# Two layers on eight cores: places for raw weights, the order of the input stage's copies, and where the last output tiles are split

## The chip, the cores and the metric

The kernel runs as one program on the 8 cores of one Trainium2 chip. Each core computes its own 128 of the 1024 frames (and what they depend on), and the cores exchange nothing. The metric is the device time in microseconds of the slowest core. The engines of a core are TensorE (PE), VectorE (DVE), ScalarE (ACT), GpSimd (POOL) and SyncE (SP), which here only issues transfers.

## The reference

The reference runs two residual layers over 16 meta tokens and 1024 frames of width 1024.

```python
def _even_layer(h, ...):
    z = _rmsnorm(h, norm_g) @ w_in                      # 1024 x 3072
    q, k, v, g_sb, u, g_ssm = jnp.split(z, [...])
    y_sb = _stick_breaking(rms(q), rms(k), v) * silu(g_sb)
    y = gelu(_s5_scan(u, log_dt, a_re, a_im, b_re, b_im, c_re, c_im, d_skip))
    y = y * sigmoid(y @ w_glu + b_glu)
    return concat([y_sb, y * silu(g_ssm)]) @ w_out      # 1024 x 1024

def _odd_layer(h, ...):
    z = _rmsnorm(h, norm_g) @ w_in                      # 1024 x 2304
    q, k, v, gate = jnp.split(z, [...])
    o = _swa_with_sinks(rms(q), rms(k), v, sinks)       # window of two chunks of 64, plus meta tokens
    return (o * silu(gate)) @ w_out

def reference(x, meta_tokens, ...):
    h = concat([meta, x]); h = h + _even_layer(h, ...); h = h + _odd_layer(h, ...)
    return h[:, N_META:]
```

The S5 scan is a diagonal complex recurrence: each group of 16 channels of u drives 64 states through matrices B, is scanned over the positions, and read out through matrices C.

## The kernel before, in words

**Weight tiles.** Every weight matrix is cut into tiles of 128 output columns (1024 x 128, which is 128 x 1024 in memory, 512 KB). TILES lists all 50 in the order in which they are used: u0-3, gs0-3 (gate of the S5 half), gb0-3 (gate of the attention half), v, k, q, then eo0-7 (even output), and for the odd layer ok, ov, oq0-7, og0-7 (gate) and oo0-7 (output). A product is done in three passes, hi x hi, lo x hi and hi x lo, for its precision. So each tile goes through four steps:

1. *load* by SyncE into one of the raw places (`send_tiles`), which first waits until the tile that was in the place is split;
2. *round* by ScalarE (`round_tile`, L213): hi = round(raw), into one of the split places; it waits until the product of the tile that was in that split place has ended, and until the load has landed;
3. *rest* by VectorE or GpSimd (`rest_tile`, L220): lo = raw - hi;
4. *product* by TensorE (`tile_product`, L234, or `row_product`, L1770, in the odd layer), 24 matmuls a tile and stretch of columns.

Raw places: two (w_raw) up to eo2, then six (w_raw and four in x_ring). x_ring holds at first three pieces of x, from 0 on scratch of VectorE's turns, and later the matrices w1. Split places: three ("a") in the even layer; in the odd layer four more ("b") and two that take x1's memory once x1 is used up (SLOTS1 says which tile gets which).

**Input stage** (`input_stage`). TensorE's order is fixed: the twelve products of u, gs0-3, then gb0-3 with the transposes w1 between them, sixteen small products "v" (states driven by u) and four products "z". Its results go round eight PSUM banks; a product waits until the bank of the one eight before it is emptied. Each engine has its own fixed order of instructions. VectorE evacuates u (`keep_u`), splits tiles, computes the powers of the recurrence, turns the input matrices (`turn_inputs`, which end with `ba_ready`, for w1), scales the gates (`scale_gate`), turns the output matrices (`turn_outputs`, which end with `ca_ready`, for z), and copies z's inputs, out of memory that the v results will take (`bbd`, `bb_kept`: ScalarE's first v copy waits for it). ScalarE rounds tiles, applies SiLU to the gates, copies w1 and v out, and issues the saves of u to DRAM, from where GpSimd gathers it in another order (`move_u`, twice 8 transfers, the second after u3's save); the v products need all of the gather.

**Odd layer** (`odd_stage`). TensorE: even output tiles, k|v, q, the gates in four pairs, and between them the attention of four items of heads: score, exps on ScalarE, normalise on VectorE, turn (transposes), weigh. After `weigh(2)` come `begin_out(0)`, `weigh(3)`, `begin_out(1)` to `(3)`, each with a pair of output tiles and the first half of the heads, then `end_out(0)` to `(3)`. `begin_out(i)` waits for both tiles of its pair to be split. VectorE's function `rest_to(t)` splits all tiles up to t that are still open. `apply_gates(n)` multiplies gates and the weighed values of item n, `round_mix` and `mix_rest` split the result into hi and lo.

## Time and profile before

| | us |
|---|---|
| median of 3 runs (lowest, highest) | 445.01 (444.5, 478.72) |
| the profiled execution | 446.21 |
| its span, slowest core (core 2) | 444.5 |
| spans of the eight cores | 440.6 to 444.5 |
| TensorE busy | 392.5 (88%) |
| VectorE busy | 303.9 (68%) |
| ScalarE busy | 202.9 (46%) |

The profiled execution's own time is 1.7 us more than its span, which counts from the first to the last instruction of the core. The input stage runs to about 129 us; the odd layer starts at 337. In the rows, PEclk is the granted TensorE clock as a share of 2.4 GHz (0.50 is 1.2 GHz). A busy TensorE is not a fast one: at the lower clock the same matmuls are busy twice as long. A row of waits names the line that waited, the engine and line that released it, the sum, the count and the longest.

### The profile page before, as it was taken

Reading aid. Unit: us, or ns where it says so; the run is one execution under the profiler, and the core shown is the slowest. Engines: PE = TensorE matmul, PEld = TensorE weight load, DVE = VectorE, ACT = ScalarE, POOL = GpSimd, SP = SyncE. Lnnn points to the kernel's source line nnn. Section 1 sums busy time; section 2 is a strip of 40 time slices with the busy share of each in tenths; the row PEclk is TensorE's granted clock in tenths of the full one; section 3 lists DMA queues with packets and bytes.
Section 4 is the critical chain, followed back from the end, with each engine's and each line's share of the span. In section 5 each row is a group of like instructions: output and inputs, shape, how many; then the busy total and the mean of one; then the engine's idle time right before and its main releaser. Section 6 shows DMA issues by size and latency. Waiting matters only on the chain. (4 is left out here: it accounts for less than half of the span.)

```text
span 444.5 us, 7977 instructions; the slowest of 8 cores (440.6 to 444.5 us)
## 1 busy us (share of the span) xinstructions
PE 392.5 (88%) x3167; PEld 359.9 (81%) x3167; DVE 303.9 (68%) x681; ACT 202.9 (46%) x387; POOL 61.3 (14%) x57
## 2 busy tenths in 40 slices
PE   0799996786779999899999999999997998899677
PEld 0799996785779999899997697566697998889367
DVE  6866879679649999533432045899965567968790
ACT  5764602254560320332423145686745567757820
POOL 1000004300131050024520100121200340000000
PEclk9999999689699999899999999899996999899869
DMA  7997268962027230012300005071200455843031
GB/s 176 332 324 237 97 194 140 209 152 77 0 26 80 99 96 2 0 49 66 124 2 1 0 1 190 1 262 54 96 1 1 153 181 207 300 156 96 0 96 47
DMA packets 16853, 48.08 MB, mean 108 GB/s; under 512 B 5504, under 2 KB 6016, under 8 KB 16672
## 3 DMA queue, kind: packets, MB, share of 16 engines
q1 hardware_dynamic: 15472, 43.24, 31.8%
q0 software_dynamic: 768, 2.16, 3.2%
q10 hardware_dynamic: 576, 2.16, 1.6%
q8 instruction: 25, 0.41, 0.4%
q14 instruction: 12, 0.10, 0.1%
HBM read 43.69 MB, written 2.69 MB: 104 GB/s over the span
## 5 line engine op out<-in xcount | busy, mean ns | idle before, releaser
L234 PE MATMUL wide<-x_hi,w_hi_a 128*128 128x352 f32 (+1 forms) x224 | 72.5, 324 | 19.9 <-DVE w_lo_a L220 19.9
L234 PE MATMUL wide<-x_lo,w_hi_a 128*128 128x352 f32 (+1 forms) x224 | 70.8, 316 | 0.0
L234 PE MATMUL wide<-x_hi,w_lo_a 128*128 128x352 f32 (+1 forms) x224 | 70.6, 315 | 0.0
L234 PEld LDWEIGHTS wide<-x_hi,w_hi_a 128*128 128x128 f32 x224 | 44.4, 198 | 20.3 <-issue 13.9
L220 POOL TENSOR_TENSOR w_lo_a<-w_raw,w_hi_a 128x1024 fp32r<-128x1024 f32 x13 | 33.7, 2595 | 118.2 <-ACT w_hi_a L213 118.2
L213 ACT ACTIVATE w_hi_a<-w_raw 128x1024 fp32r<-128x1024 f32 x32 | 33.4, 1051 | 32.5 <-PE bank L234 14.3
L234 PEld LDWEIGHTS wide<-x_lo,w_hi_a 128*128 128x128 f32 x224 | 44.5, 199 | 0.0
L234 PEld LDWEIGHTS wide<-x_hi,w_lo_a 128*128 128x128 f32 x224 | 44.4, 198 | 0.0
L1036 PE MATMUL wide<-w_hi_a,x_hi 128*128 128x256 f32 (+1 forms) x104 | 30.2, 290 | 4.5 <-PEq L441 2.5
L1036 PE MATMUL wide<-w_lo_a,x_hi 128*128 128x256 f32 (+1 forms) x104 | 30.1, 289 | 0.0
L1036 PE MATMUL wide<-w_hi_a,x_lo 128*128 128x256 f32 (+1 forms) x104 | 29.8, 287 | 0.0
L220 DVE TENSOR_TENSOR w_lo_a<-w_raw,w_hi_a 128x1024 fp32r<-128x1024 f32 x19 | 23.2, 1220 | 9.4 <-ACT w_hi_a L213 9.4
L1153 DVE TENSOR_TENSOR k_or_s<-wide,inverse_root 128x352 f32<-128x352 f32 x10 | 5.1, 523 | 33.0 <-PE wide L234 33.0
L1553 DVE TENSOR_TENSOR_SCAN stick<-stick,zero 128x896 f32<-128x896 f32 (+2 forms) x12 | 25.7, 2142 | 0.0
L1374 PE MATMUL wide<-k_or_s,ca 128*128 128x512 f32 (+2 forms) x48 | 23.7, 618 | 0.0
L1036 PEld LDWEIGHTS wide<-w_hi_a,x_hi 128*128 128x128 f32 (+1 forms) x104 | 19.6, 189 | 4.9 <-issue 2.7
L234 PE MATMUL bank<-x_hi,w_hi_a 128*128 128x352 f32 (+1 forms) x64 | 20.7, 323 | 2.1 <-DVE w_lo_a L220 2.1
L1153 DVE TENSOR_TENSOR k_or_s<-k_or_s,s_rows 128x848 f32<-128x848 f32 (+6 forms) x28 | 20.6, 734 | 1.0
L234 PE MATMUL bank<-x_lo,w_hi_a 128*128 128x352 f32 (+1 forms) x64 | 20.2, 316 | 0.0
L234 PE MATMUL bank<-x_hi,w_lo_a 128*128 128x352 f32 (+1 forms) x64 | 20.2, 315 | 0.0
L1036 PEld LDWEIGHTS wide<-w_hi_a,x_lo 128*128 128x128 f32 (+1 forms) x104 | 19.8, 191 | 0.1
L1036 PEld LDWEIGHTS wide<-w_lo_a,x_hi 128*128 128x128 f32 (+1 forms) x104 | 19.6, 189 | 0.0
(378 smaller groups left out, 1047.0 us busy)
## 6 DMA issues: line engine op xcount, KB each, us to landing
w_raw<-w_even SPq DMA_DIRECT2D x24, 512.0 KB, 4.2
x_ring<-w_odd SPq DMA_DIRECT2D x12, 512.0 KB, 3.9
ca<-x_rows SPq DMA_DIRECT2D x8, 512.0 KB, 10.7
w_raw<-w_odd SPq DMA_DIRECT2D x6, 512.0 KB, 3.9
x_ring<-wo_odd SPq DMA_DIRECT2D x5, 512.0 KB, 4.4
x_ring<-x_cols SPq DMA_DIRECT2D x3, 704.0 KB, 10.3
k_or_s<-x_cols SPq DMA_DIRECT2D x3, 704.0 KB, 13.3
w_raw<-wo_even SPq DMA_DIRECT2D x4, 512.0 KB, 5.5
```

The lines of the kernel that those rows point to most:

```text
L213: act.activation(m.split[m.split_of[i]][0], m.stage[m.stage_of[i]], ACT.Copy).then_inc(m.w_hi, 1)
L220: eng.tensor_tensor(lo, m.stage[m.stage_of[i]], hi.bitcast(F32), ALU.subtract).then_inc(lo_done(m, i)[0], 1)
L234: ins = nc.tensor.matmul(out, w[:, k], x[:, k, cols], start=(k == 0 and n == 0), stop=(k == KD - 1 and n == 2))
L1036: last = nc.tensor.matmul(out, x[:, k, cols], w[:, 0:2, k, :], start=(k == 0 and j == 0), stop=(k == KD - 1 and j == 2))
L1153: return dve.tensor_tensor(o, x, y, op)
L1374: nc.tensor.matmul(z[:, c], qd[:, i, :], m.kT[:, i // 3, c], start=True, stop=True, skip_group_check=True)
L1553: return dve.tensor_tensor_scan(back, back, zero.broadcast_to((P, n)), first, ALU.mult, ALU.add)
```

## The change

It does four things. (1) gs0, gs1, gb0 and gb1 are loaded into two places in x_ring (places 4 and 5, free when x_lo of the third piece is done) instead of w_raw's. SyncE asks for gs0 and gs1 before B, C and the last rows of x. (2) gs3 is rounded and split one step sooner, ahead of the turn of the input matrices, and each later tile of the stage one gate sooner too. (3) VectorE copies z's inputs ahead of the last two turns of output matrices instead of behind them. (4) In the odd layer there are six "b" split places instead of four, so nine beside x1's, and VectorE's rests of oo0 to oo5 are spread over its work between the items of heads; oo6 and oo7 are split behind the last rest of the mix, and ScalarE rounds oo7 behind round_mix(1).

```diff
--- before.py
+++ after.py
@@ -79,8 +79,8 @@
 
 SLOTS0 = [0, 1, 2, 0] + [1, 2, 0, 1] + [2, 0, 1, 2] + [0, 1, 2, 0, 1, 2] + [0, 1, 2, 0] + [1, 2]
 NSTAGE = (2, 6)
-NSPLIT = (3, 7)
-SLOTS1 = [0, 1, 2, 3, 4, 5, 6, 0] + [3, 4] + [5, 6, 0, 1, 3, 4] * 3 + [5, 6, 0, 1, 7, 8]
+NSPLIT = (3, 9)
+SLOTS1 = [0, 1, 2, 3, 4, 5, 6, 7] + [3, 4] + [5, 6, 7, 8, 0, 1, 3, 4] * 2 + [5, 6, 7, 8, 0, 1, 9, 10]
 NREADY = 3
 PARAMS = dict(ev=KD, od=KD, evq=1, evk=1, odq=1, odk=1, bglu=4, sinks=NH1, halo=1, ar=G2, ai=G2, ldt=G2)
 
@@ -179,6 +179,8 @@
 
     first = NT0 + NREADY
     m.stage_of = [i % NSTAGE[0] if i < first else (i - first + NSTAGE[0]) % NSTAGE[1] for i in range(len(TILES))]
+    for name, slot in (("gs0", 4), ("gs1", 5), ("gb0", 4), ("gb1", 5)):
+        m.stage_of[TILE[name]] = slot
     m.split_of = [(SLOTS0 + SLOTS1)[i] for i in range(len(TILES))]
     m.stage_prev, m.split_prev = ([max((t for t in range(i) if of[t] == of[i]), default=None) for i in range(len(TILES))]
                                   for of in (m.stage_of, m.split_of))
@@ -468,11 +470,12 @@
             send_tiles(m, sp, 4)
             row(4)
             row(5)
+            sp.wait_ge(x_lo_done, NPIECE // 2)
+            send_tiles(m, sp, 6)
             sp.dma_start(braw, a["b_states"]).then_inc(b_loaded, 16)
             sp.dma_start(craw, a["c_states"]).then_inc(c_loaded, 16)
             sp.dma_start(dcol[0:GC], a["d_cols"]).then_inc(d_loaded, 16)
 
-            send_tiles(m, sp, 5)
             for t in range(6, NBLK):
                 row(t)
             send_tiles(m, sp, last_tile + 2)
@@ -588,13 +591,15 @@
                     _, t, c = key
                     if t == NU and c == 0:
                         round_tile(m, act, TILE["gs2"])
+                    if t == NU and c == 1:
+                        round_tile(m, act, TILE["gs3"])
                     if c == NCHUNK - 1:
                         ring.wait_emptied(act, n)
                         act.dma_start(u_dram[t], uT[t % NU]).then_inc(u_saved[t], 16)
                 elif key[0] in ("gs", "gb"):
                     g, i = (4, key[1]) if key[0] == "gs" else (0, key[1])
-                    if TILE["gs0"] + 3 + (i if g else i + 4) <= TILE["v1"]:
-                        round_tile(m, act, TILE["gs0"] + 3 + (i if g else i + 4))
+                    if TILE["gs0"] + 4 + (i if g else i + 4) <= TILE["v1"]:
+                        round_tile(m, act, TILE["gs0"] + 4 + (i if g else i + 4))
                     ring.wait_emptied(act, n)
                     act.activation(m.mix[:, g + i, :], m.mix[:, g + i, :], ACT.Silu)
                 elif key[0] == "w1":
@@ -877,26 +882,31 @@
             keep_u(3, 1)
             rest_tile(m, dve, TILE["gs2"])
             keep_u(3, 2)
+            rest_tile(m, dve, TILE["gs3"])
             turn_inputs(2, 3)
             turn_inputs(5, 2)
             dve.nop().then_inc(ba_ready, 1)
+            def keep_inputs():
+                for r in range(2):
+                    dve.wait_ge(u_saved[r + 1], 16)
+                    c.link(dve.memset(bbd[r], 0.0))
+                    for e in range(2):
+                        half = slice(NST * e, NST * e + NST)
+                        ins = dve.tensor_copy(bbd[r][half, :, ODD * e:ODD * e + GC], bb[r][half])
+                ins.then_inc(bb_kept, 1)
+
             gates = [("gs", i) for i in range(4)] + [("gb", i) for i in range(4)]
             for i, key in enumerate(gates):
-                rest = TILE["gs0"] + 3 + i
+                rest = TILE["gs0"] + 4 + i
                 scale_gate(key)
                 if rest <= TILE["v1"]:
                     rest_tile(m, dve, rest)
                 if i == 1:
                     dve.wait_ge(c_copied, 2)
+                if i == 5:
+                    keep_inputs()
                 if i % 2:
                     turn_outputs(i, 2)
-            for r in range(2):
-                dve.wait_ge(u_saved[r + 1], 16)
-                c.link(dve.memset(bbd[r], 0.0))
-                for e in range(2):
-                    half = slice(NST * e, NST * e + NST)
-                    ins = dve.tensor_copy(bbd[r][half, :, ODD * e:ODD * e + GC], bb[r][half])
-            ins.then_inc(bb_kept, 1)
             dve.nop().then_inc(ca_ready, 1)
             dve.wait_ge(u_moved, 16 * 2 * TC)
             dve.tensor_copy(m.uq, m.uj[:, :, NCH - NYC:NCH]).then_inc(uq_done, 1)
@@ -2020,8 +2030,9 @@
             round_mix(0)
             pair_round(act, "oo", 2)
             gates.wait_filled(act, gate_index["og", 1])
-            pair_round(act, "oo", 3)
+            round_tile(m, act, TILE["oo6"])
             round_mix(1)
+            round_tile(m, act, TILE["oo7"])
             for i in range(NPR):
                 if outs.by[i] == "act":
                     outs.wait_filled(act, i)
@@ -2196,6 +2207,7 @@
             normalise(1)
             split_probs(0)
             maxima(2)
+            rest_to(TILE["oo1"])
             normalise(2)
             maxima(3)
             take_gates(0)
@@ -2203,15 +2215,17 @@
             take_gates(1)
             normalise(3)
             split_probs(2)
+            rest_to(TILE["oo2"])
             apply_gates(0)
             apply_gates(1)
             mix_rest(0)
             split_probs(3)
+            rest_to(TILE["oo3"])
             apply_gates(2)
-            rest_to(TILE["oo6"])
+            rest_to(TILE["oo5"])
             apply_gates(3)
+            mix_rest(1)
             rest_to(TILE["oo7"])
-            mix_rest(1)
             for i in range(NPR):
                 if outs.by[i] == "dve":
                     outs.wait_filled(dve, i)
```

VectorE in the input stage, the end of the turn of the input matrices and the first two gates. `mix<-` is a scaled gate, `w_lo_a<-` the rest of a tile, k_or_s and x_ring the turn. Before:

```order
L689 TENSOR_TENSOR x_ring<-k_or_s,a_powers 128x512
L689 TENSOR_TENSOR k_or_s<-k_or_s,a_powers 128x16x32
L689 TENSOR_TENSOR x_ring<-k_or_s,a_powers 128x512
L689 TENSOR_TENSOR k_or_s<-k_or_s,x_ring 128x16x32 x2
L689 TENSOR_TENSOR mix<-bank,inverse_root 128x208
L220 TENSOR_TENSOR w_lo_a<-w_raw,w_hi_a 128x1024
L689 TENSOR_TENSOR mix<-wide,inverse_root 128x208
```

In the changed kernel, the place ahead of the turn, behind the evacuation of u3's last part:

```order
L694 TENSOR_TENSOR s_rows<-bank,inverse_root 128x40x8
L694 TENSOR_TENSOR s_rows<-bank,inverse_root 128x2x8 x2
L222 TENSOR_TENSOR w_lo_a<-w_raw,w_hi_a 128x1024
L694 TENSOR_TENSOR k_or_s<-k_or_s,a_powers 128x16x48
L694 TENSOR_TENSOR x_ring<-k_or_s,a_powers 128x768
```

The rest of gs3 stood behind the turn and the first gate; now it stands ahead of the turn, and behind the first gate stands that of gb0, which comes from x_ring.

ScalarE in the same place: `u_reorder<-` is a save of u, `mix<-mix` the SiLU of a gate. Before:

```order
L593 DMA u_reorder<-uT 128x1056
L213 ACTIVATE w_hi_a<-w_raw 128x1024
L593 DMA u_reorder<-s_rows 128x1056
L213 ACTIVATE w_hi_a<-w_raw 128x1024
L599 ACT_TABLE_LOAD
L599 ACTIVATE mix<-mix 128x208
L213 ACTIVATE w_hi_a<-w_raw 128x1024
L599 ACTIVATE mix<-mix 128x208
```

In the changed kernel:

```order
L598 DMA u_reorder<-uT 128x1056
L215 ACTIVATE w_hi_a<-w_raw 128x1024 x2
L598 DMA u_reorder<-s_rows 128x1056
L215 ACTIVATE w_hi_a<-x_ring 128x1024
L604 ACT_TABLE_LOAD
L604 ACTIVATE mix<-mix 128x208
L215 ACTIVATE w_hi_a<-x_ring 128x1024
L604 ACTIVATE mix<-mix 128x208
```

The rounding of gs3 is now ahead of u3's save (s_rows); each later rounding is that of the next tile.

VectorE at the end of the odd layer, from the first gating. `split_mix<-` splits the turned probabilities, `mix<-mix,bank` is apply_gates, `w_lo_b`, `w_lo_a` and `split_x` are rests of output tiles. Before:

```order
L2185 TENSOR_TENSOR mix<-mix,bank 64x512 x2
L2190 TENSOR_TENSOR mix_lo<-mix,mix_hi 128x512
L2171 TENSOR_TENSOR split_mix<-wide,split_mix 128x512
L2171 TENSOR_TENSOR split_mix<-wide,split_mix 80x512
L2185 TENSOR_TENSOR mix<-mix,bank 64x512
L220 TENSOR_TENSOR w_lo_b<-w_raw,w_hi_b 128x1024
L220 TENSOR_TENSOR w_lo_b<-x_ring,w_hi_b 128x1024 x3
L220 TENSOR_TENSOR w_lo_a<-x_ring,w_hi_a 128x1024
L220 TENSOR_TENSOR w_lo_a<-w_raw,w_hi_a 128x1024
L220 TENSOR_TENSOR split_x<-w_raw,split_x 128x1024
L2185 TENSOR_TENSOR mix<-mix,bank 64x512
L220 TENSOR_TENSOR split_x<-x_ring,split_x 128x1024
```

In the changed kernel:

```order
L222 TENSOR_TENSOR w_lo_b<-x_ring,w_hi_b 128x1024
L2196 TENSOR_TENSOR mix<-mix,bank 64x512 x2
L2201 TENSOR_TENSOR mix_lo<-mix,mix_hi 128x512
L2182 TENSOR_TENSOR split_mix<-wide,split_mix 128x512
L2182 TENSOR_TENSOR split_mix<-wide,split_mix 80x512
L222 TENSOR_TENSOR w_lo_b<-x_ring,w_hi_b 128x1024
L2196 TENSOR_TENSOR mix<-mix,bank 64x512
L222 TENSOR_TENSOR w_lo_a<-x_ring,w_hi_a 128x1024
L222 TENSOR_TENSOR w_lo_a<-w_raw,w_hi_a 128x1024
L2196 TENSOR_TENSOR mix<-mix,bank 64x512
L2201 TENSOR_TENSOR mix_lo<-mix,mix_hi 128x512
L222 TENSOR_TENSOR split_x<-w_raw,split_x 128x1024
```

Of the block of seven rests behind apply_gates(2), two (oo0, oo1) went ahead of the third item's normalisation, one (oo2) ahead of the first gating, one (oo3) behind the last split of probabilities, two (oo4, oo5) stayed, and oo6 joined oo7 behind the mix.

## Rows read from the trace of the kernel before

**Rows 1.** The page's first line: span, and the range over the cores.
```profile
span 444.5 us, 7977 instructions; the slowest of 8 cores (440.6 to 444.5 us)
```

**Rows 2.** Waits of TensorE, 60 to 130 us: us in total, times, longest.
```profile
PE wide L234 <- DVE w_lo_a L220: 6.1, 1, 6.1
PE bank L668 <- ACT k_or_s L608: 5.2, 1, 5.2
...
PE bank L234 <- DVE w_lo_a L220: 2.1, 1, 2.1
```

**Rows 3.** Stretches of the input stage: us, busy and instructions by engine, clock, DMA.
```profile
66.00:73.60 7.60, 7.59 (x68) 7.41 (x67) 6.84 (x10) 3.01 (x3) 4.85 (x8) 1.00 0.64 82
68.70:113.40 44.70, 30.55 (x260) 29.25 (x259) 37.43 (x58) 15.06 (x24) 6.88 (x13) 0.87 0.67 143
79.70:84.70 5.00, 4.98 (x23) 4.98 (x24) 4.96 (x8) 0.56 (x2) 1.29 (x3) 0.50 1.06 135
114.00:120.00 6.00, 6.00 (x65) 6.00 (x66) 4.46 (x31) 4.27 (x14) 0.00 (x0) 0.60 0.00 0
```

**Rows 4.** VectorE in order: start us, us, what, [idle before <-who ended it].
```profile
68.73 0.95 DVE L689 TENSOR_TENSOR k_or_s<-k_or_s,a_powers 128x768 f32<-128x768 f32 x1
...
76.72 1.29 DVE L689 TENSOR_TENSOR k_or_s<-k_or_s,x_ring 128x512 f32<-128x512 f32 x2
...
78.45 1.22 DVE L220 TENSOR_TENSOR w_lo_a<-w_raw,w_hi_a 128x1024 fp32r<-128x1024 f32 x1
...
89.40 1.22 DVE L220 TENSOR_TENSOR w_lo_a<-w_raw,w_hi_a 128x1024 fp32r<-128x1024 f32 x1 [4.11 <-ACT w_hi_a L213]
...
106.53 0.68 DVE L689 TENSOR_TENSOR ca<-ca,a_powers 128x512 f32<-128x512 f32 x1
...
110.58 0.70 DVE L895 MEMSET s_rows<- 128x768 f32 x1 [0.23 <-DVE ca L689]
...
112.84 0.59 DVE L898 COPY uT<-k_or_s 64x256 f32<-64x256 f32 x2
```

**Rows 5.** ScalarE in order, the input stage.
```profile
69.29 1.06 ACT L213 ACTIVATE w_hi_a<-w_raw 128x1024 fp32r<-128x1024 f32 x1 [2.62 <-DVE s_rows L689]
...
88.32 1.06 ACT L213 ACTIVATE w_hi_a<-w_raw 128x1024 fp32r<-128x1024 f32 x1 [7.96 <-DMA w_raw<-w_even]
...
113.46 0.39 ACT L608 ACTIVATE k_or_s<-bank 128x264 f32<-128x264 f32 x1 [5.64 <-DVE uT L898]
```

**Rows 6.** GpSimd in order: the second gather of u.
```profile
83.41 4.17 POOL L506 DMA_DIRECT2D v_or_u<-u_reorder  x8 [12.00 <-DMA u_reorder<-s_rows]
```

**Rows 7.** VectorE in order, the end of the odd layer.
```profile
408.82 0.16 DVE L2161 TENSOR_TENSOR den<-den,sink_exp 128x4 f32<-128x4 f32 x1 [2.00 <-ACT sink_exp L1984]
...
418.11 1.39 DVE L2185 TENSOR_TENSOR mix<-mix,bank 64x512 f32<-64x512 f32 x2 [1.49 <-ACT mix L2018]
...
422.60 1.21 DVE L220 TENSOR_TENSOR w_lo_b<-w_raw,w_hi_b 128x1024 fp32r<-128x1024 f32 x1
```

**Rows 8.** ScalarE in order, the end of the odd layer.
```profile
427.29 1.06 ACT L213 ACTIVATE split_x<-w_raw 128x1024 fp32r<-128x1024 f32 x1 [5.23 <-DMA w_raw<-wo_odd]
```

**Rows 9.** Chain of work that ended last, its end: start us, us, what.
```profile
425.05 2.90 PE wide L1770 x12
427.95 0.85 PE wide L1894 x4
428.80 1.74 PE bank L1862 x6
430.54 1.42 PE wide L1770 x12
...
436.13 5.65 PE wide L1770 x48
```

**Rows 10.** Waits of TensorE near the end: the profiled core 2, then core 0.
```profile
PE wide L1770 <- DVE w_lo_b L220: 3.5, 1, 3.5
...
PE wide L1770 <- DVE w_lo_b L220: 4.5, 1, 4.5
```

## The prediction, before the changed kernel was run

> **What bounds the kernel now.** I read the page first, then TensorE's waits and the stretches with their clock, then the timelines of VectorE, ScalarE and GpSimd around each long wait, then the chain that ended last. The span is 444.5 us on the slowest of cores that all end between 440.6 and 444.5 us [rows 1]. TensorE is what all stages wait for, except at the places where it stands idle, and the change works on two of them.
>
> The first is the input stage. TensorE waits 6.1 us for a w_lo split of VectorE, 2.1 us for another, and 5.2 us for ScalarE before the second half of the "v" products [rows 2]. The reader is to see what VectorE did in the 6.1 us: from 68.73 us to 78.01 us it turned the input matrices, and the split that gs3's product waits for came only at 78.45 [rows 4], though ScalarE had rounded gs3 from 69.29 on [rows 5]. Later VectorE itself idles 4.11 us at 89.40, because ScalarE sat 7.96 us waiting for the load of gb1, which found its place free only when gs3's split was done [rows 4, 5]. In 68.70 to 113.40 VectorE is busy 37.43 of 44.70 us [rows 3]: it is the stage's limit, with some 7 us of holes. The stretch ends with VectorE's copies of the z inputs, done at 112.84 + 0.59 = 113.43, and ScalarE's first v copy starts right there, at 113.46, after 5.64 us of waiting [rows 4, 5].
>
> The second is the tail. TensorE idles 3.5 us on this core, 4.5 us on core 0 [rows 10], until VectorE has split the first two output tiles: they stand in a block of seven behind apply_gates(2), of which the first starts at 422.60 [rows 7]. From 425.05 the output products follow almost without a hole to the end at 441.8 [rows 9].
>
> **The input stage, part by part.** *Loads.* gs0, gs1, gb0, gb1 get places of their own, so gs3 can be loaded when u3 is split, gb0 when gs0 is, gb1 when gs1 is, gb2 after gs2, gb3 after gs3. All these loads are asked for by 71 us. The two loads that move ahead of B, C and three rows of x make those about a microsecond later; nothing in the trace waits for them, so I cost them at nothing. The same 16 transfers run as before, in the same total.
>
> *gs3.* Its rounding waits for gs0's product (it takes gs0's split place). From 66.00 to 73.60, 68 matmuls took 7.59 us [rows 3], 0.112 us each and 2.7 us for a product of 24. The wait began at 73.6, so gs1 ended at 70.9 and gs0 at 68.2. Rounding takes 1.06 us [rows 5], so it is done near 69.3; VectorE, free at 68.73, waits 0.6 us and splits by 70.4. TensorE no longer stops at 73.6, and runs gs3 to 76.3. Queued behind ScalarE's wait is the save of u3, 0.4 us later than before; who waits for it is GpSimd's second gather (below).
>
> *What is late next.* gb0. VectorE turns the input matrices (9.3 us) first, scales gs0, and splits gb0 by 70.4 + 9.3 + 0.3 + 1.2 = 81.2. TensorE idles from 76.3 to 81.2. So the idle time is mostly moved, not removed, and what counts is VectorE's chain: the 4.11 us at 89.40 and its like are gone, as gb1, gb2 and gb3 are in place when wanted. It now ends at 68.7 + 0.6 + 37.4 + about 1.5 for two short waits on roundings = 108.2 instead of 113.4.
>
> *z's inputs ahead.* The copies (from 110.58 to 113.43, 2.85 us) go ahead of the turn of outputs 5 and 6. The v copies then no longer wait for them, but for ScalarE's own order: it must first see gb2 scaled, which is one turn (106.53 to 110.35, 3.8 us) and one scaling before the end, at 104.1; then come two silus and four w1 copies, some 2.7 us. The first v copy starts near 107, against 113.46: **6.4 us earlier**. From there the rest of the stage (v, z, two barriers) is as long as before.
>
> *Clock.* This is the unknown. The granted clock was 0.50 in 79.70 to 84.70, after the idle 6.1 us, and 0.60 in 114 to 120, after the idle 5.2 us; there 65 matmuls took 6.00 us [rows 3]: 0.74 us for a v product of eight, so 0.89 at 0.50 (1.2 GHz) and 0.44 at 1.00 (2.4 GHz). The change leaves TensorE idle from 76.3 to 81.2 and from about 98 (its banks are full) to 104.1. If the low level falls on all the v products still open at 104.1, they take 14 x 0.89 = 12.5 us, to 116.6 against about 120: 3.5 us gained. If all run at 2.4 GHz, the last eight take 3.6 instead of about 6: 6.4 + 2.5, some 9.0 gained. I take 6.5, the same mix as before, as the idle time before them is about as long as it was.
>
> **The tail.** Two splits (oo0, oo1) of 1.2 us, pipelined some 2.3 together, move into the 2.00 us in which VectorE waits before 408.82: 0.3 us is added there at most. One moves into the 1.49 us before 418.11: nothing [rows 7]. One goes behind split_probs(3), where only apply_gates(2) waits. So TensorE starts its output products when weigh(2) ends, 3.5 us (here) or 4.5 us (core 0) sooner [rows 10]. The places of oo6 and oo7 come free at 409, so ScalarE's 5.23 us of waiting for a load [rows 8] goes. What is late next is oo7, rounded only after round_mix(1). Here, with the low clock as before, begin_out(0) runs from 421.5 for 2.90 + 0.85 and weigh(3) for some 1.9 [rows 9], to 427.2. Then come the gating (one half of the 1.39 of [rows 7]), its rounding (0.6, half a tile) and, on VectorE, the rest of the mix and the splits of oo6 and oo7 (0.6 + 1.15 + 1.15): begin_out(3) starts near 431.4, and 431.4 + 1.42 + 0.43 + 5.65 = 438.9 against 441.8 [rows 9], 2.9 us. On core 0, with its wait of 4.5, the same steps give about 4. I take **3.5**; ends 2.5 and 4.5.
>
> The nine split places of the odd layer allow roundings to go further ahead, but ScalarE's order is the same until the last pair, and the trace shows no wait of it for a product there: nothing.
>
> **A rule against it.** The hole of 3.5 us follows a stretch in which TensorE worked in short pieces, with a wait of VectorE and ScalarE between them [rows 7], and the first 12 output matmuls take 2.90 us where later ones take 1.42 [rows 9]. The Trainium skill, "TensorE: Matmul & The Clock Gate", section "A second HAM failure mode: psum-queue depth-cycling", says that short idles between groups, repeated often enough, make the clock swing by themselves. By it the low level stays in the tail though the long hole goes, and the tail gives 2.5 instead of 3.5.
>
> **Sum.** The profiled execution took 446.2 us: 446.2 - 6.5 - 3.5 = 436.2. It lies 1.2 above the median of 445.0, so the forecast is **435.0 us**. The border of "faster" (2%, about what a measurement can tell from no change) is 436.1.
>
> **Rivals.**
> 1. *The clock takes it back* (both new idle stretches end in the low level during the v products, and the tail keeps it): 3.5 + 2.5 = 6.0 us, 439. For it: both stretches after idle time above were low. Against: before, the same number of low stretches is already paid. Chance 0.26.
> 2. *Only one part pays*, because the next stage turns out to wait for something that did not move: the input's 6.5 or the tail's 3.5 alone, 438.5 to 441.5. For it: nothing in the trace; each stage starts at a barrier. 0.1.
> 3. *Both at their upper ends*: 9.0 + 4.5, 431.5. 0.09.
> 4. *Slower: the gather of u comes too late.* The second gather waited 12.00 us for u3's save [rows 6], as the first gather filled the transfer engines; now gb2's and gb3's loads compete in the same microseconds. It has time until 104 before v is held. From landing to the stage's end is v and z, about 18 us, so the change breaks even when it lands at 115 and gives 450.5 us when it lands at 120. Against: it is issued from 83.41 on, in 4.17 us, and no v product waits for it now; the loads in competition are the same number, only earlier. 0.03. The Trainium skill, "DMA: Bandwidth & Descriptors", section "Issuing engines are not separate DMA queues", says that transfers from all issuing engines share the same 16 engines and interleave; ScalarE's 7.96 us for gb1 beside the gather agrees.
> 5. *It does nothing*, as VectorE's order hides a wait I missed: 445. 0.03.
>
> **How the numbers follow.** The forecast has the other 0.49, with a range of its own of 433 to 437. Range 431.5 to 440.5: it takes in the lower and upper ends of the clock and leaves out most of rivals 4 and 5 and half of 2. Faster by over 2%: nearly all of rival 3, 0.43 of the forecast's 0.49, and a little of rival 1: 0.54. Slower by over 2% would need 454: 0.02. Within 2%: 0.44.
>
> **What would show it.** Right: no wait of 6 us before gs3 and none of VectorE over 1.5 us up to its last turn; TensorE's first long wait in the stage before gb0, 4 to 5 us; the first v copy of ScalarE near 107; in the tail no idle time over 1.5 us after weigh(2), and a hole of up to 2.5 us before begin_out(3). Wrong: the loads of gb2 or gb3 landing after 88, a v product that waits for the gather, a clock of 0.5 over the whole of v.

## The result, and the profile after

The changed kernel took **438.7 us** (median of 4 runs, 438.45 to 438.76) against 445.07 beside it: a ratio of 0.986, 95% interval 0.9845 to 0.9872, or 6.3 us (5.7 to 6.9). The forecast was 435.0 with a range of 431.5 to 440.5. The direction and the range held; the gain was 6.3 where 10 were forecast, and faster by over 2%, to which the forecast had given 0.54, did not come: it is 1.4%. (In some executions of any of these kernels two or more cores of a die run at a lower clock for long; the ratios leave out those that this made clearly slower, and for two experiments too few others were left for a ratio, so they are read by the six undisturbed cores of their profile.)

The span of the profiled execution is 437.0 us, against 444.5 [rows 1], and the slowest core is now core 1. The page's first line, then the view of the cores (span, mean granted TensorE clock), of which four stand here:

```profile
span 437.0 us, 7974 instructions; the slowest of 8 cores (431.9 to 437.0 us)
```

```profile
core 0: 433.9 us, clock 0.965
core 1: 437.0 us, clock 0.957
core 2: 431.9 us, clock 0.964
core 3: 435.8 us, clock 0.957
```

Cores 0, 2, 4 and 6 end before their neighbours 1, 3, 5 and 7; the tail will show 1.4 us of it.

**Input stage.** TensorE's waits from 60 to 130 us on core 1 (total, times, longest), to set beside [rows 2]:

```profile
PE wide L673 <- DVE mix L694: 5.5, 1, 5.5
PE wide L236 <- DVE w_lo_a L222: 5.2, 1, 5.2
```

The waits of 6.1 and 2.1 us for splits have become one of 5.2 us, and it stands before gb0. The wait for ScalarE's copies of v is gone; in its place is one of 5.5 us before the third v product, ended by VectorE. VectorE and then ScalarE in order, to set beside [rows 4, 5]:

```profile
68.89 1.23 DVE L222 TENSOR_TENSOR w_lo_a<-w_raw,w_hi_a 128x1024 fp32r<-128x1024 f32 x1 [0.54 <-ACT w_hi_a L215]
70.03 0.95 DVE L694 TENSOR_TENSOR k_or_s<-k_or_s,a_powers 128x768 f32<-128x768 f32 x1
...
79.75 1.22 DVE L222 TENSOR_TENSOR w_lo_a<-x_ring,w_hi_a 128x1024 fp32r<-128x1024 f32 x1
...
93.86 1.23 DVE L222 TENSOR_TENSOR w_lo_a<-w_raw,w_hi_a 128x1024 fp32r<-128x1024 f32 x1 [0.51 <-ACT w_hi_a L215]
...
96.48 1.23 DVE L222 TENSOR_TENSOR w_lo_a<-w_raw,w_hi_a 128x1024 fp32r<-128x1024 f32 x1 [1.11 <-ACT w_hi_a L215]
97.82 0.70 DVE L892 MEMSET s_rows<- 128x768 f32 x1
...
104.56 0.66 DVE L694 TENSOR_TENSOR mix<-wide,inverse_root 128x208 f32<-128x208 f32 x2
...
108.27 0.68 DVE L694 TENSOR_TENSOR ca<-ca,s_query 128x512 f32<-128x512 f32 x1
```

```profile
92.77 1.06 ACT L215 ACTIVATE w_hi_a<-w_raw 128x1024 fp32r<-128x1024 f32 x1 [4.35 <-DMA w_raw<-w_even]
...
104.97 0.38 ACT L604 ACTIVATE mix<-mix 128x208 f32<-128x208 f32 x1 [7.28 <-DVE mix L694]
...
107.43 0.41 ACT L613 ACTIVATE k_or_s<-bank 128x264 f32<-128x264 f32 x1
```

gs3 is split at 68.89, ahead of the turn, and from there to the last turn (over at 108.95) VectorE never waits more than 1.11 us on this core, and never more than 1.56 on any (core 4). The copies stand at 97.82. gb2 is scaled at 104.56: TensorE, with its eight banks full, and ScalarE (7.28 us idle) both wait for that. The first v copy is at 107.43, against 113.46 [rows 5]. One wait was not foreseen, ScalarE's 4.35 us for the load of v0, and it costs VectorE only 0.51. The loads of gb2 and gb3 land at 76.3 and 84.8 us (87.3 at the latest, on core 6), so that sign of being wrong stayed away.

The clock over the v products (stretch; busy and instructions of PE, PEld, DVE, ACT, POOL; PEclk; DMA share; GB/s):

```profile
98.00:105.00 7.00, 1.60 (x21) 1.18 (x19) 6.60 (x14) 0.03 (x1) 0.00 (x0) 0.94 0.01 3
105.00:111.00 6.00, 5.92 (x54) 5.83 (x56) 5.65 (x18) 5.02 (x14) 0.00 (x0) 0.50 0.01 3
111.00:116.00 5.00, 5.00 (x78) 5.00 (x75) 3.28 (x21) 3.23 (x9) 1.43 (x1) 1.00 0.00 0
```

**Tail.** Waits of TensorE from 400 us on core 1 [rows 10], then the end of the chain that ended last [rows 9], on core 1 and on core 4:

```profile
PE wide L1780 <- DVE split_x L222: 2.3, 1, 2.3
```

```profile
423.83 1.15 DVE split_x L222
...
425.07 2.90 PE wide L1780 x12
427.96 0.72 PE wide L1904 x4
428.69 5.68 PE wide L1780 x48
```

```profile
423.90 1.06 PE wide L1780 x9
424.95 0.44 PE wide L1904 x4
425.40 5.68 PE wide L1780 x48
```

The hole of 3.5 to 4.5 us is gone; what is left is 2.3 us before `begin_out(3)`, ended by VectorE's split of oo7 (`split_x`). Behind it core 1 takes 2.90 us for twelve output matmuls and 0.72 for four additions of the residual; core 4 had the same hole and shows 1.06 for the nine that fall into the stretch, and 0.44. The clock of these stretches tells why, core 1 first, then core 4 (columns as above):

```profile
425.00:428.00 3.00, 2.93 (x14) 2.96 (x15) 0.00 (x0) 0.00 (x0) 0.00 (x0) 0.50 0.02 5
```

```profile
423.30:426.30 3.00, 2.99 (x26) 3.00 (x27) 0.00 (x0) 0.00 (x0) 0.00 (x0) 1.00 0.00 0
```

ScalarE's last wait before the output is now one for VectorE's gating, where it had been one for a load [rows 8]:

```profile
421.34 0.63 ACT L2013 ACTIVATE mix_hi<-mix 128x512 fp32r<-128x512 f32 x1 [3.82 <-DVE mix L2196]
```

**The stages, core by core.** Three marks were read from each core's rows: ScalarE's first v copy, the end of the last z product, and the stretch from the end of weigh(1) to the core's end (the tail). Medians over eight cores, us:

| | first v copy | last z product | tail | time |
|---|---|---|---|---|
| before | 110.6 | 124.4 | 28.8 | 445.07 |
| after | 106.9 | 119.8 | 25.0 on cores 0, 2, 4, 6; 26.4 on 1, 3, 5, 7 | 438.7 |

How far such a median may be trusted is seen from five profiles with the same input stage (after, e1, e6, e9 and e10 below): 119.8, 120.0, 119.8, 120.7 and 120.7.

From the last z product to the end of weigh(1) it is 288.6 us before and 289.0 after (medians): the gain was made at the two places and nowhere else.

### The profile page after: what moved, and what is told of

Read it like the earlier page. It is cut to its first block and busy times, and to the rows that moved or that the text cites. A ratio compares the mean times of both kernels' runs of the same rounds, so it can differ in the third digit from the quotient of the medians.

```text
span 437.0 us, 7974 instructions; the slowest of 8 cores (431.9 to 437.0 us)
## 1 busy us (share of the span) xinstructions
PE 391.8 (90%) x3167; PEld 360.5 (82%) x3167; DVE 305.3 (70%) x681; ACT 203.0 (46%) x387; POOL 60.1 (14%) x57
## 5 line engine op out<-in xcount | busy, mean ns | idle before, releaser
L222 POOL TENSOR_TENSOR w_lo_a<-w_raw,w_hi_a 128x1024 fp32r<-128x1024 f32 x13 | 32.5, 2504 | 120.5 <-ACT w_hi_a L215 120.5
L215 ACT ACTIVATE w_hi_a<-w_raw 128x1024 fp32r<-128x1024 f32 x25 | 26.1, 1051 | 22.4 <-PE bank L236 16.1
L222 DVE TENSOR_TENSOR w_lo_b<-x_ring,w_hi_b 128x1024 fp32r<-128x1024 f32 x16 | 19.2, 1218 | 0.5 <-ACT w_hi_b L215 0.4
L509 POOL DMA_DIRECT2D v_or_u<-u_reorder x16 | 9.0, 571 | 76.3 <-DMA u_reorder<-uT 62.8
## 6 DMA issues: line engine op xcount, KB each, us to landing
k_or_s<-x_cols SPq DMA_DIRECT2D x3, 704.0 KB, 12.4
```

The source lines that it names most:

```text
L215: act.activation(m.split[m.split_of[i]][0], m.stage[m.stage_of[i]], ACT.Copy).then_inc(m.w_hi, 1)
L222: eng.tensor_tensor(lo, m.stage[m.stage_of[i]], hi.bitcast(F32), ALU.subtract).then_inc(lo_done(m, i)[0], 1)
L509: pool.dma_start(m.uj[GC * j:GC * j + GC, 8 * t0:8 * t1, :], u_dram[t0:t1].rearrange("t (g c) j s -> j c (t g) s", c=GC)[j]).then_inc(u_mo ...
```

## The experiments

My theory: the input stage pays what VectorE's and ScalarE's first v copy gain, the tail what VectorE's block of splits had held up, both corrected by where TensorE's clock is low. The rivals: only one part pays; the clock takes the gain back whatever is done.

### Each part alone

`e1_input_only` leaves the odd layer as before (NSPLIT, SLOTS1, rests and roundings), `e2_tail_only` leaves the input stage as before.

> The input stage's three changes alone (places, gs3 and what follows split one step sooner, z's inputs copied ahead); the odd layer as before. My theory now: the stage ends where VectorE's chain and then the v and z products end, and the profile after shows it ending 4 to 5 us sooner on most cores, not 6.5, because the profiled core of before was later than its neighbours by 2.5 us there. So: 4.0 to 4.8 us faster than before (440.5), the stage's end near 120, the rest unchanged. Rival (the two parts lean on each other, or the next stage gives it back): under 3 us. By the prediction's own term: 6.5.

> The odd layer's changes alone; the input stage as before. Prediction's term: 3.5 (ends 2.5 and 4.5), or 2.5 if the low clock stays in the tail. The profile after shows the stretch from the last product of attention's second item to the end shorter by 3.6 us on the cores whose tail ran at the full clock and by 2.3 us on those that had it low for 3.4 us; the slowest core sets the time. So: 2.3 to 3.0 faster (442 to 442.7), with the low clock in some cores' tails. Rival, the parts are not additive: under 1.5. With the input part apart, the two should add up to the 6.3 measured for both.

e1: ratio 0.9896 (0.9872 to 0.992), which is 4.6 us of 445.07 (3.6 to 5.7; times given "by the ratio" below are worked out like this). First v copy 106.4, last z product 120.0, tail 28.8. e2: 0.9918 (0.9889 to 0.9946), 3.6 us faster (2.4 to 4.9), more than the 2.3 to 3.0 expected. Last z product 124.8, tail 25.0 on all eight cores: the low clock that I had expected in some tails was behind the hole on none.

Both parts pay, and "only one part pays" falls. They add to 8.2 us, where both together gave 6.3; with their intervals the two numbers can just meet, so the difference itself is not certain. The trace has a place for most of it: in e2 no core was at 1.2 GHz behind the hole, in the changed kernel four of eight were, and there the tail is 26.4 instead of 25.0. The low clock stood elsewhere in e2, ahead of the hole, as TensorE's row on core 5 shows against the stretch behind it:

```profile
419.00:422.40 3.40, 3.40 (x13) 2.39 (x12) 2.70 (x5) 3.17 (x4) 0.00 (x0) 0.50 0.00 0
429.00:435.00 6.00, 4.75 (x41) 4.78 (x42) 1.15 (x2) 0.39 (x1) 0.00 (x0) 1.00 0.01 3
```

There it costs nothing: TensorE is 0.8 us later with `begin_out(2)`, its wait for VectorE is 1.5 instead of 2.3, and `begin_out(3)` starts 14.6 us after weigh(1) either way.

### The two halves of the input part

`e3_input_copies_last` is e1 with z's inputs copied at the end of VectorE's order, as before; `e4_copies_ahead_only` is the kernel before with these copies ahead:

```diff
...
+                if i == 5:
+                    keep_inputs()
                 if i % 2:
                     turn_outputs(i, 2)
-            for r in range(2):
-                dve.wait_ge(u_saved[r + 1], 16)
...
-            ins.then_inc(bb_kept, 1)
```

> The places and the sooner splits of the input stage, but z's inputs copied at the end of VectorE's order as before; odd layer as before. VectorE's chain ends at the same time as in the kernel with the copies ahead (109), and the first v copy waits for that end, 1.6 us later than the 107.4 it had. TensorE can start its v products 2.8 us sooner (gb2 is scaled at 101.7 instead of 104.6), but stands with full banks. Theory (VectorE's chain is what counts, the copies' place only shifts who waits): 3.0 to 4.0 us faster than before. Rival, the copies ahead carry most of the gain (the forecast's 6.4 came through them): under 1.5 us faster.

> Only z's inputs copied ahead; places, splits and odd layer as before. VectorE's chain has the same work and the same holes, so it ends when it did, at 110.9 on a typical core; gb2 is scaled 2.8 us later, the first v copy comes 1.5 to 2 us sooner. Theory: 0 to 1.5 us faster. Rival (copies ahead carry the gain): 3 us or more. Third case: slower by 1 to 2 us, if v's products, now started later, end the stage.

e3: ratio 0.9926 (0.9908 to 0.9944), 3.3 us faster; first v copy 108.5, last z product 121.8. e4: first v copy 108.0, last z product 121.1, 3.3 us sooner than before, by six cores. e3 went as the theory had it. For e4 I had said 0 to 1.5 us, or 3 if the copies ahead carry the gain: it is 3.3, yet the copies do not carry it alone, as e3 shows. VectorE's chain ends about where it did (before with the copies, at 110.5 on core 1; here with the last turn, at 110.9), but it is not what the stage waits for. The last turn and the first v copy on core 1 of e4, then the first v copy on core 1 of e3:

```profile
110.20 0.68 DVE L689 TENSOR_TENSOR ca<-ca,s_query 128x512 f32<-128x512 f32 x1
```

```profile
108.22 0.41 ACT L608 ACTIVATE k_or_s<-bank 128x264 f32<-128x264 f32 x1
```

```profile
108.27 0.39 ACT L613 ACTIVATE k_or_s<-bank 128x264 f32<-128x264 f32 x1 [4.50 <-DVE uT L904]
```

In e4 the first v copy no longer waits for VectorE's end and comes 2.6 us sooner. On every undisturbed core of the kernels so far the last z product ends 12.4 to 14.2 us behind that copy, and the medians are 13.7 before, 13.8 after, and 13.0 to 13.7 in e1 to e4. So the first v copy is a mark that the stage goes by. Before and in e3 VectorE's end holds it (4.50 us of waiting for its copies on core 1 of e3), in after, e1 and e4 the scaling of gb2, which also lets TensorE go on. Each half moves it 2.1 to 2.6 us, both 3.7 to 4.2. Within the first half, the places for the loads and the sooner splits were not run apart.

### What holds v now

`e5_gates_ahead` is the changed kernel with two scalings moved:

```diff
-                scale_gate(key)
+                if i < 6:
+                    scale_gate(key)
...
                 if i == 5:
+                    scale_gate(gates[6])
+                    scale_gate(gates[7])
                     keep_inputs()
```

> The changed kernel, and VectorE scales gb2 and gb3 (both products are done by 97.6) ahead of z's copies and of the turn of outputs 5 and 6, not behind them. Theory: the 5.0 to 5.5 us for which TensorE stands idle before its third v product, and ScalarE before its second silu to last, hang on these two scalings alone. Then the first v copy comes near 101.4 instead of 107.4, v ends near 108, z starts when VectorE's chain ends (109), and the stage ends 4 to 5 us sooner, near 115.5 on a typical core; the time is 434 to 435. Rival (the transfers of u or the clock hold v instead): under 2 us sooner.

Ratio 0.9779 (0.968 to 0.9877), a wide interval, as one of its four executions took 438.62 us and the others 432.92 to 434.14; median 433.9 us, where the changed kernel has 438.7. ScalarE on core 0 and TensorE's waits on the same core:

```profile
97.90 0.38 ACT L604 ACTIVATE mix<-mix 128x208 f32<-128x208 f32 x1 [0.34 <-DVE mix L694]
...
101.15 0.39 ACT L613 ACTIVATE k_or_s<-bank 128x264 f32<-128x264 f32 x1 [0.65 <-DVE uT L895]
```

```profile
PE wide L236 <- DVE w_lo_a L222: 5.2, 1, 5.2
PE bank L685 <- issue: 3.2, 1, 3.2
```

The first v copy comes at 100.9 (median), the wait before the third v product is gone, and the last z product ends at 116.2. Now z waits 3.2 us for VectorE's last turn ("issue" here: it ended at 108.84 and z starts at 109.0), so the mark no longer holds: from first v copy to last z product it is 15.0 us on four cores and 16.7 on the four (1, 2, 3 and 5) on which the clock was low for 3.4 us in z. Only now does VectorE's chain set the end of the stage. Of the 4.8 us, 3.6 are the stage, and the rest is the tail, which was 25.0 on all eight cores; nothing in this edit reaches the tail, and no run shows why none of them was low there.

### The clock over v

`e8_filled_before_v` gives TensorE 46 products (NFILL) with unused results right before its first v product, so that the idle time of 5.0 to 5.5 us before the third is filled:

```diff
                     b = ring.bank(n)
+                    if g2 == 0:
+                        for j in range(NFILL):
+                            nc.tensor.matmul(b[:, 0:NQ], m.split[0][0][:, j % KD], m.xhi[:, j % KD, Q0:Q0 + NQ],
+                                             start=True, stop=True)
```

> The changed kernel, and TensorE does 46 extra products of 208 columns (results unused, 5.1 us) right before its first v product, where it stands idle for 5.0 to 5.5 us a little later. All that VectorE and ScalarE wait for stays. Theory (the low clock over the v products follows from the idle time ahead of it): the 3.4 or 6.8 us at 1.2 GHz from 102 on go, v's products from the third on take 1.5 to 2.7 us less, the stage ends near 118 on a typical core, the time is 436 to 437.5. Rival (the low stretch comes anyway, 24 us after the one at 78): the stretch stays, no change or slightly slower.

Ratio 0.978 (0.975 to 0.981), 435.3 us by the ratio. The v products from the third to the last, then z, on core 1 of the changed kernel and of e8:

```profile
105.10:114.50 9.40, 9.40 (x114) 9.28 (x115) 8.64 (x38) 7.76 (x21) 0.00 (x0) 0.69 0.01 2
114.50:121.40 6.90, 6.90 (x65) 6.68 (x62) 0.18 (x1) 3.92 (x7) 3.51 (x1) 1.00 0.01 2
```

```profile
104.90:112.00 7.10, 6.84 (x115) 6.62 (x116) 6.64 (x25) 6.98 (x21) 0.00 (x0) 1.00 0.02 5
112.00:118.90 6.90, 6.90 (x64) 6.64 (x61) 2.24 (x13) 3.91 (x7) 3.51 (x1) 1.00 0.00 0
```

The same v products (114 and 115 matmuls in the rows) take 7.1 us at full clock and 9.4 at a mean of 0.69. In e8 no core of eight was low between its third v product and the end of z; in the changed kernel all were, for 2.7 to 5.9 us. From the third v product to the last z product it is 14.0 us on all eight cores, where the changed kernel has 14.8 to 16.4 (median 16.1), and the last z product is at 117.8 instead of 119.8: the low clock behind the idle time cost some 2 us, and they can be bought back with useless work. The rest of e8's 3.4 us is the tail: 25.0 to 25.1 on all cores, none low behind the hole, 1.4 less than on the slow half of the changed kernel's cores. That part can't be put down to the added products: e5's tails are the same without them.

`e12_gb0_between_turns` asks the opposite, whether the 5.2 us of idle time before gb0 cost anything:

```diff
             turn_inputs(2, 3)
+            rest_tile(m, dve, TILE["gb0"])
             turn_inputs(5, 2)
...
-                if rest <= TILE["v1"]:
+                if TILE["gb0"] < rest <= TILE["v1"]:
```

> The changed kernel, with gb0 split between the two turns of input matrices instead of behind both. TensorE's wait of 5.2 us before gb0 falls to about 1 us, and 1 to 2 us come back before w1 and gb1. Theory (idle time that VectorE's chain covers costs nothing): the stage ends where it did, 119.3 to 121.4, time 438 to 439. Rival (the 6.8 us at the low clock from 78 on, which follow this wait, cost the stage something): the low stretch there is gone or shorter and the stage ends 1 us or more sooner.

```profile
PE wide L673 <- DVE mix L694: 5.0, 1, 5.0
...
PE bank L236 <- DVE w_lo_a L222: 2.0, 1, 2.0
...
PE wide L236 <- DVE w_lo_a L222: 1.0, 1, 1.0
```

```profile
82.00:89.80 7.80, 6.86 (x34) 6.86 (x35) 7.73 (x12) 2.55 (x4) 4.17 (x8) 0.56 0.64 109
```

The wait before gb0 fell from 5.2 to 1.0 us and came back as 2.0, 1.1 and 0.9; the low stretch stayed, a little later (0.56 in 82 to 89.8), 6.8 us long on five of the six undisturbed cores and 3.4 on core 4. The last z product is at 120.8 on these six, at the upper end of the kernels that have this stage unchanged (119.8 to 120.7), and not sooner. That idle time is covered: it is about as long as the one before v, and so is the low stretch behind it, but VectorE sets the pace there, not TensorE. The low stretch itself was not taken away here, so its own price is shown only as far as VectorE's rows do: between 79.75 and 92.98 VectorE waits for nothing.

### The tail

`e9_seven_places` takes back NSPLIT and SLOTS1 alone.

> The changed kernel with the seven split places of before in the odd layer (and the old assignment), the splits spread out as in the change. Prediction's term for the nine places: nothing. Then the stretch from the end of weigh(1) to the end stays 25.0 us (26.4 where the low clock falls behind the hole), the middle stays at 288 to 289 us, and the time at 438 to 439. Rival (the spread splits need the two more places, as roundings would wait for products): the tail is longer by 1 us or more.

Ratio 0.9873 (0.9846 to 0.99), the changed kernel's is 0.9859. Tail 26.5 on seven cores (all low behind the hole), 25.0 on one. The two more places do nothing that can be seen, as forecast.

`e6_last_pair_on_pool` gives the last pair's splits to GpSimd, `e10_one_on_pool` only oo6:

```diff
-        m.lo_by += ["pool" if i < NT0 + NREADY else "dve" for i in range(NT0, len(TILES))]
+        m.lo_by += ["pool" if i < NT0 + NREADY or i >= TILE["oo6"] else "dve" for i in range(NT0, len(TILES))]
...
             round_tile(m, act, TILE["oo6"])
+            round_tile(m, act, TILE["oo7"])
             round_mix(1)
-            round_tile(m, act, TILE["oo7"])
```

In e10 the test is `i == TILE["oo6"]`, and `rest_to(TILE["oo7"])` stands ahead of `mix_rest(1)`.

> The changed kernel, with oo6 and oo7 split by GpSimd (2.5 us each) instead of VectorE, and oo7 rounded ahead of round_mix(1). Theory: the hole before begin_out(3) is VectorE's queue (its splits of oo6 and oo7 come last, until 14.6 us after weigh(1)), so it goes: from the end of weigh(1) to the end 22.7 to 23.5 us instead of 25.0, and on cores that have the low clock right behind the hole 23 to 24.5 instead of 26.4. 1.5 to 3 us faster than the changed kernel, 435.5 to 437. Rival: GpSimd slows VectorE down beside it, or its 5 us for two tiles end no sooner: no gain.

> The changed kernel, with oo6 alone split by GpSimd, which took 5.24 us for it beside a working VectorE, and oo7, rounded ahead of round_mix(1), split by VectorE before mix_rest(1). Theory (the hole before begin_out(3) is the queue of splits): oo6 is done 12.3 us after the end of weigh(1), oo7 at 12.2; TensorE is done with begin_out(2) at 12.3, so the hole all but goes and the tail takes 22.8 to 23.3 us, where no low clock falls in it; with 3.4 us of it, up to 24.6. The time is 436.5 to 437.5. Rival (with TensorE busy without a hole the low clock comes all the same, later, where TensorE sets the end): tail 24.5 or more on most cores, no gain.

e6: ratio 0.9876 (0.9837 to 0.9916), tail 25.6 to 28.4. The rival was right in that there is no gain; but it is GpSimd that takes longer, and VectorE's two splits do not. What a split of GpSimd takes in the changed kernel (the page's costliest groups: count, busy, mean ns, idle before), then GpSimd in e6, core 1:

```profile
L222 POOL TENSOR_TENSOR w_lo_a<-w_raw,w_hi_a 128x1024 fp32r<-128x1024 f32 x13 | 32.5, 2504 | 120.5 <-ACT w_hi_a L215 120.5
```

```profile
415.48 5.24 POOL L222 TENSOR_TENSOR split_x<-w_raw,split_x 128x1024 fp32r<-128x1024 f32 x1 [60.46 <-ACT split_x L215]
420.68 2.79 POOL L222 TENSOR_TENSOR split_x<-x_ring,split_x 128x1024 fp32r<-128x1024 f32 x1
```

A mean of 2.50 us has become 5.24 for the first. VectorE's two splits beside it end at 418.5 undisturbed (1.21 each), and GpSimd is done 2.2 us behind them. The hole grew to 2.9 us on six cores (2.2 on the other two), and on three of the six 6.8 us of low clock stood around its end.

e10: ratio 0.9833 (0.98 to 0.9866), 437.6 us by the ratio (its own median is 438.1), 1.1 less than the changed kernel, though the intervals overlap; the tail shows it better, 24.0 on all eight cores, with a hole of 1.2 on six of them. VectorE and GpSimd on core 1:

```profile
418.44 1.21 DVE L222 TENSOR_TENSOR w_lo_a<-w_raw,w_hi_a 128x1024 fp32r<-128x1024 f32 x1
...
420.39 2.58 DVE L222 TENSOR_TENSOR split_x<-x_ring,split_x 128x1024 fp32r<-128x1024 f32 x1
```

```profile
416.65 5.24 POOL L222 TENSOR_TENSOR split_x<-w_raw,split_x 128x1024 fp32r<-128x1024 f32 x1 [60.47 <-ACT split_x L215]
```

Now the waiting goes both ways: GpSimd ends at 421.89, 2.3 us behind VectorE's pair of splits, and VectorE's split of oo7, begun at 420.39, takes 2.58 us, to 1.1 us behind GpSimd's end. By these times the two do not split side by side in either kernel. The Trainium skill, "SBUF — State Buffer", section "SBUF: two separate sides", says that a VectorE operation with two SBUF inputs and a GpSimd one that reads SBUF exclude each other for a whole instruction, and that the one that starts first goes first. These rows agree with the first half (5.24 and 2.58 us instead of 2.50 and 1.21) and not with the second: GpSimd's split is recorded from 416.65 on, yet VectorE's splits from 417.30 and 418.44 ran undisturbed and GpSimd ended 2.3 us behind them. The expected 12.3 for both splits became 13.5 by it, and the tail 24.0 instead of 22.8 to 23.3. The rival (low clock where TensorE sets the end) did not come: six cores had none from weigh(1) to the end, two only ahead of where the hole had been.

### Together

`e7_both` is e5 and e6. `e13_combined` is e5 with e10's tail and 28 products with unused results before z:

```diff
                     pe.wait_ge(bb_kept, 1)
+                    ring.wait_free(pe, n)
+                    if q == 0:
+                        for j in range(28):
+                            nc.tensor.matmul(ring.bank(n)[:, 0:NQ], m.split[0][0][:, j % KD], m.xhi[:, j % KD, Q0:Q0 + NQ],
+                                             start=True, stop=True)
                     pe.wait_ge(ca_ready, 1)
-                    ring.wait_free(pe, n)
```

> The last two edits together. They lie 290 us apart with barriers between, so their gains add: about 430 us (6 to 8 less than the changed kernel), if each pays as expected. Rival (a gain at one place is taken back by where the low clock falls later): 433 or more.

> Gates scaled ahead of the copies, oo6 split by GpSimd and oo7 ahead of mix_rest(1), and 28 extra products of 208 columns (results unused, 3.1 us) in the 3.3 us for which TensorE otherwise waits for VectorE's last turn before the z products. Theory: the first brings the stage's end to 116, the third takes away the low clock that fell on the z products of four cores (stage's end 115.8 on all, the latest no longer 117.8), the second makes the tail 24.0 us. Sum from the profile of the kernel with the gates ahead, 433.9 median: 1.0 for the tail and up to 1 for the slowest core's stage, so 431.5 to 433. Rival (the low clock moves to another stretch in which TensorE sets the end): 434 or more.

e7: ratio 0.9802 (0.972 to 0.9883), no better than e5 alone and far from the 430 us expected. The last z product is at 116.7 (116.2 in e5), the tail 25.6 to 27.2: what e6 was to add, it did not have. e13: ratio **0.9692** (0.9675 to 0.9709), median **431.1 us** (430.94 to 431.44), 13.7 us below before and 7.6 below the changed kernel, a little under the 431.5 to 433 expected. First v copy 99.7, last z product 115.0, no core low over v or z, tail 24.0 on all. The z products take 7.2 us on all eight cores, where e5 has 8.8 on four of them. The 28 products before z were not run alone, and this profile was 1.2 us ahead of e5's at the first v copy already, so what they bring by themselves is shown only as these 1.6 us on half the cores. On core 1 the filled stretch, then z:

```profile
107.00:110.20 3.20, 3.20 (x29) 3.13 (x28) 3.02 (x5) 0.39 (x1) 3.14 (x1) 1.00 0.00 0
110.20:117.40 7.20, 7.20 (x65) 6.93 (x64) 5.22 (x31) 3.52 (x6) 0.39 (x1) 1.00 0.01 2
```

## Why the prediction was right or wrong

**Input stage: mechanism right, size off.** Its steps came as said, or nearly: gs3 split ahead of the turn; the first long wait before gb0 (5.2 us, a little over the "4 to 5" forecast); no wait of VectorE over 1.5 us from there to its last turn (1.11; 1.56 on core 4); its chain ending at 108.9 (108.2); TensorE idle from 99.6 to 105.1 with full banks (98 to 104.1); first v copy 107.4 on the slowest core, 106.9 in the middle ("near 107"); v and z as long behind it as before (13.8 and 13.7 us). Off is the term "6.4 us earlier", which measured 3.7 in the middle. It was read as 107 against 113.46, and 113.46 was the profiled core's own: the other seven have 110.1 to 111.4. That core came to this stage a microsecond later than the rest, and its VectorE then waited 4.11, 0.50 and 1.62 us where core 0's waited 3.66 and 0.95. The two slowest cores compared (127.1 against 121.4) give 5.7, a typical core 4.6, e1 4.6. The excess of one core was counted as gain, and the forecast then took off another 1.2 us, as the profile before lay that much above its median; the one after lies at its median. It is not that this core is a slow one: in e2, which has the same input stage, cores 1 and 5 are late (first v copy 113.0 and 112.3). And curing it alone would have brought little, as core 4 ended only 0.3 us before it (444.2). "VectorE is the stage's limit" was also too strong: after the change its last turn ends at 108.95 and z starts at 114.3; z waits for it only in e5 and in e7 and e13, which build on e5.

**The clock in the input stage.** I took the same mix as before. The low time between the third v product and the end of z was 6.8 us before (median) and is 5.4 after, so the clock took nothing back there, as rival 1 would have had it; but some 2 us of it were to be had (e8), less than the upper bound's 2.5.

**Tail: mechanism right, size off on half the cores.** The hole behind weigh(2) went, ScalarE's wait of 5.23 us for a load went, what is late next is oo7, and the hole before `begin_out(3)` is 2.3 us (1.5 on cores 0 and 6; up to 2.5 forecast). `begin_out(3)` starts 14.6 us after weigh(1); the forecast's 431.4 is 15.4 behind it on its core. On cores with a full clock behind the hole the gain is 3.8 (28.8 against 25.0, as in e2), where 3.5 was said; on the other four it is 2.4, and one of these is the slowest. This is the one place where the Trainium skill's rule, "TensorE: Matmul & The Clock Gate", section "A second HAM failure mode: psum-queue depth-cycling", had the better number, with its tail of 2.5 for a clock that stays low though the long hole goes: it fits cores 1, 3, 5 and 7, not the others. The number is all that it had: on these cores the low clock stands behind one hole of 2.3 us, and no run shows that short idles are what brings it.

**The sum.** From profiled execution to profiled execution it is 444.5 - 437.0 = 7.5 us of span, where 10.0 were forecast: 5.7 for 6.5 in the input stage, 2.0 for 3.5 in the tail (28.5 to 26.5), and 0.2 lost between them. The rest of the distance from 435.0 to 438.7 is the step from profile to median, 1.2 forecast and none found.

**Rivals.** Rival 1 has the number nearest to the measured one (439), by accident: it came in half, in the tail and not in the input stage. Its 6.0 us are 3.5 and 2.5, where the profiles have 5.7 and 2.0 and no step of 1.2 to the median. Rival 3 did not come, as neither part reached its upper end. Rivals 2 and 5 fall by e1 and e2. Rival 4 did not come: no v product waited for the gather in any kernel (in the changed one it has landed by 93.4 on every core). The loads beside it did take longer, 14.7 us for gb3's on core 1, where one of the same size took 4.0 at 46 us, but only v0's, asked for later, was waited for. The nine places gave nothing, as said (e9). The loads moved ahead were not tested alone; VectorE's last evacuation of u3 ends at 67.6 us (median) in both kernels, so they show no cost up to there.

**Left open.** Why the low clock falls behind the hole on some cores and not on others. Over the profiles of after, e2, e5, e8, e9 and e12 (undisturbed cores) there is a pattern. Where the low stretch came about 3 us after weigh(1), TensorE was 0.8 us later and the hole before `begin_out(3)` 1.5 us: on 23 such cores none was low behind the hole. The other 23 cores had no low stretch there and a hole of 2.3 us, and 12 of them were low behind it. In e6 and e7 it came even on five cores that had been low before, 1.5 us into the next products; with the hole of 1.2 us or none (e10) it never came. That is a pattern, not a cause: nothing says which 12 of the 23.

## What to carry to other kernels

Size a term from the middle core, not from the slowest one: a chain read off the slowest core holds what came late on that core alone. When a producer's banks are full, look for the one small instruction that empties them and where it stands in its engine's order: two scalings of 0.3 us, moved ahead of 6.7 us of copies and turns, took 3.6 us off the stage. Idle time ahead of a stretch that TensorE bounds costs twice, in itself and by the clock behind it; shortening idle time that lies under another engine's chain gained nothing here (e12).

## What the runs showed of the hardware

The low clock behind idle time can be kept off with useless products: 5.1 us of them (e8) took 3.4 to 6.8 us at 1.2 GHz away on eight cores of eight, and 2.0 us off the stage. By their times GpSimd's and VectorE's splits do not run side by side: 5.24 us for one that takes 2.50 in the mean, and 2.58 for one of 1.21, and the one recorded as begun first is not always the first done. Neighbouring cores with the same program and the same hole of 2.3 us had different clocks behind it, and the tails differ by 1.4 us for that alone.
